# Token factor of the norm applied after the key and value projections, scale-only hidden state, and conv slabs moved between the attention heads

**Trace summary.** One profiled execution on the slowest core, in us unless ns is written; L12 is line 12 of the kernel. 1 busy time (PEld: TensorE's weight loads), 2 busy tenths in 40 slices (PEclk: granted clock), 3 DMA queues, 4 the chain that ended last, 5 costly groups with the idle time before them and its releaser, 6 DMA issues.

```text
span 271.0 us, 3067 instructions; the slowest of 8 cores (265.7 to 271.0 us)
## 1 busy us (share of the span) xinstructions
PE 229.8 (85%) x1089; PEld 194.1 (72%) x1089; DVE 196.1 (72%) x332; ACT 140.5 (52%) x182; POOL 157.7 (58%) x139
## 2 busy tenths in 40 slices
PE   0237379999978999999999999999598898799990
PEld 0226358888855788888888888888598697699860
DVE  0486799960647699994999899511999989984635
ACT  1564486754697644303922533236352697847422
POOL 6511856643479333901873897189999589903330
PEclk9999999889979998899988998898789999856996
DMA  6999999847000093005708480487436750000442
GB/s 147 279 336 338 335 356 345 302 99 278 28 0 0 5 262 122 0 0 163 227 0 203 154 255 11 143 218 258 157 118 198 271 190 0 4 1 12 141 157 79
DMA packets 11075, 41.94 MB, mean 155 GB/s; under 512 B 1458, under 2 KB 1458, under 8 KB 10036
## 3 DMA queue, kind: packets, MB, share of 16 engines
q1 hardware_dynamic: 10772, 41.72, 48.3%
q10 hardware_dynamic: 288, 0.03, 0.1%
HBM read 41.22 MB, written 0.52 MB: 154 GB/s over the span
## 4 chain that ended last, share of the span: by engine, by line
PE 60%; DVE 17%; DMA 11%; ACT 4%; issue 3%; SPq 3%; POOL 1%; DVEq 0%
PE ps_l L1148 9%; DMA ada<-w_ada 7%; PE ps_m L1148 4%; DMA ring_raw<-stream 4%; PE ps_m L1256 4%; PE ps_l L1040 3%; PE ps_l L1038 3%; PE ps_l L1039 3%; PE ps_p L1038 3%; PE ps_p L1039 3%; PE ps_p L1040 3%; PE ps_m L1090 2%; PE ps_m L1089 2%; PE ps_m L1088 2%; SPq L348 2%
## 5 line engine op out<-in xcount | busy, mean ns | idle before, releaser
L432 POOL TENSOR_TENSOR ring_lo<-ring_raw,ring_hi 128x1024 fp32r<-128x1024 f32 x39 | 97.7, 2524 | 62.0 <-ACT ring_hi L530 57.1
L530 ACT ACTIVATE ring_hi<-ring_raw 128x1024 fp32r<-128x1024 f32 x39 | 40.8, 1056 | 40.3 <-DMA ring_raw<-stream 40.2
L865 DVE TENSOR_SCALAR_CACHE_REDUCE over<-score,cand 128x1024 bf16<-128x1024 f32 x32 | 40.9, 1278 | 0.9
L1148 PE MATMUL ps_l<-wv_hi,h_both 128*128 128x512 f32 x96 | 32.5, 415 | 0.0
L1148 PEld LDWEIGHTS ps_l<-wv_hi,h_both 128*128 128x128 f32 x96 | 19.7, 205 | 4.1
L759 DVE CUSTOM_DVE_ANT_0 ada<-ada,ps_m,vec 128x1024 f32<-128x1024 f32 x16 | 19.8, 1273 | 3.6 <-DMA ada<-w_ada 3.6
L1148 PE MATMUL ps_l<-wv_lo,h_both 128*128 128x512 f32 x48 | 19.9, 415 | 0.0
L1256 PEld LDWEIGHTS ps_m<-v_s,pt 128*128 128x128 f32 x128 | 18.7, 227 | 0.6
L1256 PE MATMUL ps_m<-v_s,pt 128*128 128x128 f32 x128 | 18.6, 307 | 0.0
L443 POOL TENSOR_TENSOR x_in<-x_in,r_all 128x1024 f32<-128x1024 f32 x5 | 12.0, 2400 | 7.2 <-DVE h_both L767 7.2
L481 POOL TENSOR_TENSOR late_b<-late_b,ring_raw 128x1024 f32<-128x1024 f32 x4 | 9.6, 2392 | 7.8 <-ACT ring_raw L641 7.7
(11 more groups left out here) (226 smaller groups left out, 636.3 us busy)
## 6 DMA issues: line engine op xcount, KB each, us to landing
ring_raw<-stream SPq DMA_DIRECT2D x47, 512.0 KB, 5.8
ada<-w_ada SPq DMA_DIRECT2D x8, 1024.0 KB, 25.7
x_in<-xt SPq DMA_DIRECT2D x8, 512.0 KB, 11.0
wv_raw<-w_v SPq DMA_DIRECT2D x4, 512.0 KB, 7.9
k_raw<-w_k SPq DMA_DIRECT2D x1, 512.0 KB, 13.7
late_b<-xo SPq DMA_DIRECT2D x1, 512.0 KB, 5.8
late_b<-final_gain SPq DMA_DIRECT2D x1, 512.0 KB, 6.4
out<-late_a SPq DMA_DIRECT2D x2, 256.0 KB, 2.4
```

Of the source, the lines that this page charges most:

```text
L432: G.tensor_tensor(part(ring_lo, name), part(ring_raw, name), part(ring_hi, name).bitcast(F32), ALU.subtract).then_inc(w_low, 1)
L530: A.activation(part(ring_hi, name), part(ring_raw, name), ACT.Copy).then_inc(w_high, 1)
L865: link(V.tensor_scalar(over[:], score[:], cand[:, 0:1].bitcast(F32), 0.0, ALU.is_ge, ALU.add, accum_out=cnt[:, 0:1]))
L1148: ins = T.matmul(dst, h[:, kt, tok], w[:, kt, :], start=(i == 0), stop=(i == 3 * KT - 1))
```

**Timings so far.**

- time, median of two runs: 274.73 us (272.77 and 276.69)
- profiled execution: 272.74 us, span of its slowest core 271.0 us
- TensorE busy: 229.8 us (85%), 1089 matmuls
- VectorE busy: 196.1 us (72%)
- GpSimd busy: 157.7 us (58%)
- ScalarE busy: 140.5 us (52%)
- DMA: 41.94 MB, mean 155 GB/s

**Computes.**

```python
def rmsnorm(x): return x * rsqrt(mean(x * x, -1) + 1e-6)

shift, scale, gate = split(silu(c) @ w_ada + b_ada, 3)      # 1024 each
h = rmsnorm(x) * (1 + scale) + shift                        # 1024 tokens x 1024
cb, cc, cx, cz, q, k, v, az, qi, ki, wi = split(h @ w_in)   # 9 groups of 512 (8 heads x 64), then 64 and 8
conv_out = cb * (conv_b + causal_dwconv3(cc * cx))
ki = layernorm(ki, idx_k_gain, idx_k_bias)
score = sum_h wi[h] * idx_scale * relu(qi[h] @ ki.T)        # causal
sel = top_k(score, 256)                                     # keys of each query
p = softmax(q @ k[sel].T / 8 - slope * distance)
y = concat(conv_out, p @ v[sel])
y = group_rmsnorm(y) * mix_norm_gain * silu(concat(cz, az))
out = rmsnorm(x + gate * (y @ w_out)) * final_gain
```

**Change tried.**

- The squares and the sum of x go on, but x is no longer multiplied by r. The state is split as x * (1 + scale), as soon as the slice's own scale is there. Loads come in the order x, scale half of w_ada per slice; the shift half of w_ada comes in a second round.
- r multiplies the keys and the indexer key in PSUM (VectorE, one pass of 128 x 1024 for each of the four key groups), and the values at their PSUM reads (per-partition scalar). Shift's part of the keys is left out where softmax cancels it; of the indexer key it is a bias column; of the values it is a row `b_v`, computed with 16 small matmuls and added after the weighted sum (8 small VectorE operations).
- Only the core's own 130 tokens get the full state (`h_own`), which the query, gate and conv projections read.
- The first two key groups are finished slice by slice; the third is computed around the indexer chain, the fourth in part between the score matmuls.
- The ring has 5 slots. Seven of eight conv slabs move from ahead of the first head to between the first heads, the conv norm behind the heads, and the output projection's first two slices behind the last head.

```diff
-            for kt in range(KT):
-                sp.dma_start(x_in[:, kt, :], xt[:, kt, :]).then_inc(x_loaded[kt], 16)
...
-            load_ada(0)
+            load_x(0)
+            load_ada(0, 0)
             sp.dma_start(wki_raw[:].rearrange("p k n -> p (k n)"), w_ki).then_inc(ki_in, 16)
             load("k0")
-            load_ada(1)
+            load_x(1)
+            load_ada(0, 1)
             load("k1")
             for kt in range(2, KT):
-                load_ada(kt)
+                load_x(kt)
+                load_ada(0, kt)
+            sp.dma_start(k2_raw[:], w_k2).then_inc(k2_in, 16)
+            for kt in range(KT):
+                load_ada(1, kt)
...
+            def scaled_high(kt):
+                act.wait_ge(mod_made, kt + 1)
+                A.activation(h_hi[:, kt, :], x_in[:, kt, :], ACT.Copy, scale=mod[:, 0, kt:kt + 1]).then_inc(h_high, 1)
...
+            def scaled_low(kt):
+                dve.wait_ge(h_high, kt + 1)
+                V.scalar_tensor_tensor(h_lo[:, kt, :], x_in[:, kt, :], mod[:, 0, kt:kt + 1], h_hi[:, kt, :].bitcast(F32),
+                                       ALU.mult, ALU.subtract).then_inc(h_low, 1)
...
+            for kt in range(1, KT):
...
+                modulate(0, kt, silu_bank if kt < 6 else silu_row[:])
+                sum_square(kt)
+                scaled_low(kt)
...
+            def keys_scaled(c):
+
+                dve.wait_ge(w_used, USED[f"k{c}"] + 1)
+                V.tensor_tensor(bank_of_k(c), bank_of_k(c), in_halves(r_all[:]), ALU.mult).then_inc(k_scaled, 1)
...
+            shift(0)
+            shift(1)
+            dve.wait_ge(r_root, 1)
+            V.reciprocal(root[:, 1, :], root[:, 0, :]).then_inc(r_inverse, 1)
+            shift(2)
+            shift(3)
+            dve.wait_ge(r_copied, 1)
+            keys_scaled(0)
...
+            V.tensor_tensor(k_raw[:], ps_l[:, 0, :], r_all[:], ALU.mult).then_inc(k_raw_made, 1)
+            shift(4)
+            keys_low(0)
+            shift(5)
+            shift(6)
+            shift(7)
+            keys_scaled(1)
...
+            pe.wait_ge(r_copied, 1)
+            keys_half(2, 0, 0, 6)
+            pe.wait_ge(mod_made, 2 * KT)
...
+            last.then_inc(ki_bias_mm, 1)
+            keys_half(2, 0, 6, KT)
             pe.wait_ge(ki_copied, 1)
...
+            value_passes(6)
+
...
+            for kt in range(KT):
+                T.matmul(ps_p[0:2, 0, :], shift2[:, kt, :], wv_hi[:, kt, :], start=(kt == 0), stop=False)
+                last = T.matmul(ps_p[0:2, 0, :], shift2[:, kt, :], wv_lo[:, kt, :], start=False, stop=(kt == KT - 1))
+            last.then_inc(bv_summed, 1)
+            value_passes(7)
...
+            conv_slab(0, 0)
+            logits(0)
+            conv_slab(0, 1)
+            logits(1)
...
             for h in range(HEADS):
                 turn_p(h)
-                if 1 <= h < HEADS - 2:
+                if h + 2 < HEADS:
                     logits(h + 2)
+                if h < 3:
+                    conv_slab(h + 1, 0)
+                    conv_slab(h + 1, 1)
                 if h >= 1:
                     weigh(h - 1)
...
-                if h == 6:
-                    project_out(0)
-                if h == 7:
-                    project_out(1)
             weigh(HEADS - 1)
```

More of the change, by code:

```diff
@@ L51 @@
 SLAB = 1024
-SLOTS = 6
+SLOTS = 5
 STREAM = (["k0", "k1"] + [f"qi{i}" for i in range(4)] + ["k3"]
@@ L57, with build @@
 PLACE = {n: i for i, n in enumerate(STREAM)}
-SPLIT = {n: i for i, n in enumerate(n for n in STREAM[:6] + ["k2"] + STREAM[6:] if n[0] != "g")}
-USED = {n: i for i, n in enumerate(["k0"] + [f"qi{i}" for i in range(4)] + ["k1"] + list(SPLIT)[6:])}
-def build(nc, xt, xo, vecs, core, w_ki, w_ada, w_v, w_k2, stream, gate_bias, fgain_in, out):
+SPLIT = {n: i for i, n in enumerate(n for n in STREAM[:2] + ["k2"] + STREAM[2:] if n[0] != "g")}
+USED = {n: i for i, n in enumerate(["k0", "k1"] + [f"qi{i}" for i in range(4)] + ["k2"] + list(SPLIT)[7:])}
+def build(nc, xt, xo, vecs, w_ki, w_ada, w_v, w_k2, stream, gate_bias, fgain_in, out):
     with ExitStack() as ctx:
@@ L166, in build @@
         y_sq, y_c, o_raw, tap_out = row(late_a, 0), row(late_a, 4), row(late_a, 5), late_a[:, 3, HALF:HALF + P]
+        b_v2, b_v = row(late_a, 3), late_a[:, 5, HALF:S]
         conv_in = late_b[:, 0:CT, 0:4 * CW].rearrange("p t (a c n) -> p t a c n", a=2, c=2)
@@ L281, in build @@
         out_done = sem("out_done")
+        silu_saved = sem("silu_saved")
+        own_scaled = sem("own_scaled")
+        own_made = sem("own_made")
+        own_high = sem("own_high")
+        own_low = sem("own_low")
+        k_raw_made = sem("k_raw_made")
+        k_scaled = sem("k_scaled")
+        ki_bias_mm = sem("ki_bias_mm")
+        ki_bias = sem("ki_bias")
+        shift_high = sem("shift_high")
+        shift_low = sem("shift_low")
+        bv_summed = sem("bv_summed")
+        bv_taken = sem("bv_taken")
+        bv_spread = sem("bv_spread")
+        bv_copied = sem("bv_copied")
+        o_shifted = sem("o_shifted")
         block = ctx.enter_context(nc.Block())
@@ L462, in _ @@
                                 ALU.subtract).then_inc(wv_low, 1)
-            for group in ("az", "cz", "cb"):
+            for group in ("az", "cz", "cb", "q"):
                 for i in range(4):
@@ L481, in _, with conv_product @@
                 G.tensor_tensor(gate_part, gate_part, part(ring_raw, f"g{k}", k=2, n=HALF), ALU.add).then_inc(gate_added, 1)
[L482 to L486, removed]
+            def conv_product(t):
                 pool.wait_ge(conv_copied, t + 1)
@@ L492, in _ @@
                                 ALU.mult).then_inc(u_made, 1)
+            for t in range(CT - 1):
+                slab_low(f"cc{t}")
+                slab_low(f"cx{t}")
+            conv_product(0)
+            slab_low(f"cc{CT - 1}")
+            conv_product(1)
+            slab_low(f"cx{CT - 1}")
+            conv_product(2)
+            conv_product(3)
             pool.wait_ge(u_made, CT)
@@ L507, in _ @@
                     G.tensor_tensor(dst, dst, tap_out, ALU.add).then_inc(conv_tap, 1)
-            for i in range(KT):
+            for i in range(1, KT):
                 slab_low(f"wo{i}")
@@ L513, in _, with square, slab_high @@
             A = nc.scalar
-            act.dma_start(vec[:], vecs).then_inc(vec_in, 16)
-            act.dma_start(own[:], core).then_inc(vec_in, 16)
-            act.wait_ge(vec_in, 32)
-            act.wait_ge(const_step, 1)
[L518 to L523, removed]
+            act.wait_ge(vec_in, 16)
+            A.activation(silu_c[:, 0, :], vec[:, V_C:V_C + KT], ACT.Tanh, scale=0.5).then_inc(silu_tanh, 1)
+            def square(kt):
+                act.wait_ge(x_loaded[kt], 16)
+                if kt >= 4:
+                    act.wait_ge(x_summed, kt - 3)
+                A.activation(sq[:, sq_slot(kt), :], x_in[:, kt, :], ACT.Square).then_inc(x_sq, 1)
+            def scaled_high(kt):
+                act.wait_ge(mod_made, kt + 1)
+                A.activation(h_hi[:, kt, :], x_in[:, kt, :], ACT.Copy, scale=mod[:, 0, kt:kt + 1]).then_inc(h_high, 1)
+            def slab_high(name):
+                act.wait_ge(*loaded(name))
+                A.activation(part(ring_hi, name), part(ring_raw, name), ACT.Copy).then_inc(w_high, 1)
+            act.wait_ge(const_step, 1)
+            A.activation(tiny[:, 0:1], eps[:], ACT.Sqrt)
+            square(0)
+            scaled_high(0)
             act.wait_ge(ki_in, 16)
@@ L527, in _ @@
             A.activation(wi_cat[:, :, 0:HEADS], wki_raw[:, :, HD:KIW], ACT.Copy).then_inc(ki_w_high, 1)
-            def slab_high(name):
-                act.wait_ge(*loaded(name))
-                A.activation(part(ring_hi, name), part(ring_raw, name), ACT.Copy).then_inc(w_high, 1)
[L532 to L540, removed]
-                A.activation(h_hi[:, kt, :], x_in[:, kt, :], ACT.Copy).then_inc(h_high, 1)
@@ L543, in _ @@
             slab_high("k0")
+            square(1)
+            scaled_high(1)
             slab_high("k1")
-            hidden_high(0)
-            act.wait_ge(x_scaled, 3)
-            A.activation(in_halves(r_all[:]), ps_p[:], ACT.Copy).then_inc(r_copied, 1)
-            for kt in range(1, 6):
-                hidden_high(kt)
-            slab_high("qi0")
-            hidden_high(6)
-            hidden_high(7)
-            slab_high("qi1")
+            for kt in range(2, KT):
+                square(kt)
+                if kt == 6:
+                    act.wait_ge(mod_made, 6)
+                    A.activation(in_halves(silu_row[:]), ps_m[:], ACT.Copy).then_inc(silu_saved, 1)
+                scaled_high(kt)
@@ L609, in value_high @@
                     act.wait_ge(rel_added, HEADS)
-                A.activation(v_s[:, t, :, 0:HD], groups(bank_of_v(t)), ACT.Copy).then_inc(v_high, 1)
+                A.activation(v_s[:, t, :, 0:HD], groups(bank_of_v(t)), ACT.Copy, scale=root[:, 1, t:t + 1]).then_inc(v_high, 1)
```

(196 more changed lines are left out.)

445 lines of the change are left out of this document (206 added, 239 removed).

**Forecast.** The prediction took TensorE to bound the kernel, busy nearly without a gap from 35.9 us to the selection. Span 271 - 25 (selection) + 10 (conv slabs) = 256 us, 258 us of time, range 249 to 268.

**After the run.** The edit cost 8.1% of the run time.

The change made the kernel slower: 294.49 us against 271.96 us for the kernel before in the same series, a ratio of 1.081 (95% interval 1.076 to 1.086), where 258 us had been forecast. Two further series gave the same ratio: 292.0 us (1.084, interval 1.074 to 1.094) and 293.99 us (1.079, interval 1.071 to 1.087). The profiled execution has a span of 292.9 us. In some executions the cores of one die run slower than the others at a lower granted clock: a ratio with its interval leaves those out, a median alone does not.

The account below looks back on a forecast made before the run.

Parts of the forecast that it names:

- the 25 us at the selection: Span sum: selection ending at about 179 instead of 203.9 us, entered as 25 us off the 271.
- TensorE starts 20 us sooner: Start: first matmul at about 15 us instead of 35.9; index key and two key groups done at about 47, some 20 ahead.
- The stretch behind it gives back 8 to 10 us of waits, and the scores begin 4 us sooner: Before the index query: shift's second w_ada round and eight VectorE passes make TensorE wait 8 to 10 us; scores 4 sooner.
- The key matmuls moved ahead of the scores shorten what follows, so that the selection ends at 179 us instead of 203.9: Scores to selection: third key group and rest of second already done; VectorE's selection, which waited 11.3 us for values, ends sooner.
- The 4 us and the 15.5 us of matmuls: Before the selection: scores start 4 us sooner, with 66 key matmuls, 15.5 us, already behind TensorE.
- The conv slabs between the heads cost 10 us net: Behind the selection: seven slabs of 16 matmuls, some 14 us, of which some 4 us fit in gaps.
- Nothing else changes behind the heads: After the last head: the prediction gave no term for this stretch; the sum held only -25 and +10 us.
- its strongest way to fail: VectorE's shift chain and GpSimd's late conv chain put back the start's whole gain, at 275 us; slower was given 0.04.

**Why the prediction was wrong.**

The forecast was 258 us and a faster kernel; the kernel took 294.5 us, 8.1% longer than before. The main cause of the longer time is what now follows the last head: from its last matmul to the end of the output projection the kernel before needs 9.0 us and the changed one 25.4. The heads add another 10.2 us, and the 21 us won at the start reach the selection as 4. Against the forecast, in which the span was 271 - 25 + 10 = 256 us, two terms missed: the 25 us at the selection were 4, and the end behind the heads, which had no term, cost 16.4.

- *TensorE starts 20 us sooner.* Right for the start: its first projection matmul fell from 35.4 to 14.2 us (forecast: about 15), and the index key was through at 49.5 us (forecast: 47). The lead of 20 us that had been written for that point was 13.8 already, because the kernel before had its index key done at 63.3 us.

- *The stretch behind it gives back 8 to 10 us of waits, and the scores begin 4 us sooner.* This step failed, and with it most of the gain: they began 11.6 us later (89.0 instead of 77.4). The waits alone were sized about right (on the slowest core TensorE waited 7.3 us for the shift and 1.3 us at the index query), but the distance was not a sum of waits. From the index key's last matmul to the index query went 23.9 us instead of 2.9, a serial chain of r, the full state of the core's own tokens, index key, shift passes, key splits, bias and weight split across ScalarE, GpSimd and VectorE. The matmuls put in its place fill only a part of it, and from the index query to the scores it took 15.4 us instead of 11.2 with more key work in between. Without the shift's second round the first of these distances was 4.8 us shorter (19.0 against 23.8) and the selection 5.2 us earlier, so a late start of the scores passes through whole; the other steps of the chain were not removed singly.

- *The key matmuls moved ahead of the scores shorten what follows, so that the selection ends at 179 us instead of 203.9.* The 4 us and the 15.5 us of matmuls given for this make 19.5, where 25 was put into the sum. The shortening itself came near: from the scores to the end of the selection went 90.4 us instead of 107.3, 16.9 less. The selection ended at 198.7 us because this stretch began 12.9 us later. VectorE alone now sets its pace (68.2 to 68.9 us of bisection in every version of the changed kernel, then about 21), so further matmuls taken out of it would bring little.

- *The conv slabs between the heads cost 10 us net.* Right in size, in part by luck: the heads took 58.1 us instead of 47.9, but they had also lost the first two slices of the output projection, which are worth about 3 us (12 matmuls 0.23 us apart; the kernel before took 44.5 us for its heads without them, on another chip). Six of the seven slabs stand between the heads; with these nearly emptied (84 matmuls less) the kernel was 7.7 us faster, 284.35 against 292.0 us. The forecast also named the conv chain on GpSimd, with the output weights' low parts behind it, as its strongest way to fail. That chain does make TensorE wait (4.2 us for the conv taps on the slowest core), but 275 us was far too little, and it is not what holds the end.

- *Nothing else changes behind the heads.* This was not said but was in the sum, at nothing, and it measured 16.4 us. The first two slices of the output projection moved behind the last head, and the ring shrank from 6 slots to 5. The last three slabs of the output weights then can be loaded only when the projections of the first three slices have freed their slots: load, ScalarE's high part and GpSimd's low part of each now lie in the end. In the kernel before the last two of these loads were issued from 249 to 254 us, while the last heads still ran, and only the last split came behind them. With buffers of their own for the three slabs, and nothing else changed, the kernel took 285.8 us instead of 294.0, and the end 17.1 instead of 25.2 us. The kernel before, given the late projections and late loads alone, was 8 to 9 us slower (291.1 against 281.8 us by the medians on one chip), its end taking 20.1 us.

- *Undoing the tail's order in the changed kernel.* With the conv slabs, the gate sums, the conv norm and the first two output projections put back where the kernel before has them, it took 286.4 us, a ratio of 1.040, not the time of before. The end was down to 10.9 us, but the conv slabs, which had been free in the kernel before because TensorE finished the values 15 us ahead of the selection, had six such microseconds left and delayed the first logits to 12.5 us after the selection. Making the selection sooner without making the values sooner had removed the place where they hid.

The other 8 us of the longer end (17.1 against 9.0 us, with the three loads freed) can be read from the traces, though no run takes them apart. Between the last head and the first projection lie 3.4 us, where the kernel before goes straight on, because the transposes of the conv part and its high and low parts now stand there. It then has 12 matmuls more, 2.8 us at 0.23 us each, and 6 to 12 of its matmuls on each core start 0.43 us apart, some 2 us. What stays open: which step of the 24 us chain, other than the shift, costs most, and why the heads of the changed kernel take 52.4 us instead of 47.9 even in the old order; TensorE stands idle there for 10.0 instead of 4.1 us.

**What to carry to other kernels.**

Before moving work off a bottleneck engine's start, follow the chain that the saved time must pass: here VectorE's bisection hung on the start of the scores, and every microsecond by which that start came late was lost at the selection. When a consumer is moved later in a kernel with a ring of buffers, look at what reuses its slots: every slab loaded behind it moves too, with its splits, and engines that work in order make everything queued behind those splits wait as well. Work that fills another engine's wait is free only as long as that wait exists.

**What the runs showed of the hardware.**

- A long wait can cost TensorE twice. In the kernel after, it waited 5.1 us at 274.4 us and the next matmuls of 512 columns started 0.43 us apart until about 284.5, then 0.23 us apart; the granted clock was 0.54 and 0.62 of full at 262 to 268 and 280 to 286 us, where the kernel before had 1.00 from 250 to 260 with no gap. The two spacings belong to the two levels, 1.2 and 2.4 GHz. After a wait of 1.3 us at 271.5 us the matmuls stayed 0.23 us apart. The Trainium skill, "TensorE: Matmul & The Clock Gate", section "Wait — 56ns, not 53.3ns?", gives 426.7 ns for 512 columns on the cold array and 215.7 ns on the warm one: the trace agrees with the first and shows some 11 ns more than the second (15 steps took 3.40 us from 61.7 us on in the kernel before).

- Two small VectorE operations of 128x64 with both tensors in SBUF took 3.7 us beside GpSimd's splits of 128x1024, in the kernel after and in the kernel before with the late end, and 0.48 us with GpSimd idle. In the kernel after the pair ended at 279.5 us, GpSimd's two splits at 279.4. The Trainium skill, "SBUF — State Buffer", section "SBUF: two separate sides", says that VectorE with two SBUF inputs and a GpSimd operation that reads SBUF exclude each other for a whole instruction; the trace agrees.

- The kernel before took 271 to 273 us in three series and 281.8 us in a fourth, on another chip, so an edit can be weighed only against a kernel that ran on the same chip.
